# Fourteen slots instead of eight for part of a weight stream, and a new order of its units

### What does this kernel compute?

```
h      = layer_norm(x)
z      = h @ w_in                # ssm input, query latent, kv latent, rope key, two gates
attn   = latent attention: (rms(c_q) @ w_uq), (rms(c_kv) @ w_ukv), block-causal softmax, 16 heads
y      = gelu(s5_ssm(u))         # 64 groups of 64 complex states, a linear recurrence in time
ssm    = y * sigmoid(y @ w_glu)
merged = sigmoid(g_attn) * (attn @ w_proj_attn) + sigmoid(g_ssm) * (ssm @ w_proj_ssm)
h      = layer_norm(alpha * h + merged @ w_out)
q      = h @ w_pq                # then two top-16 of 128 keys for 8 heads, top-16 of the sums
out    = layer_norm(alpha * h + sum_k gate_k * gelu(h . u_tab[e_k]) * v_tab[e_k])   # 128 experts a token
```

### What was edited?

1. The order. `PLAN` is rewritten up to `mix_T`; from `out` on it is the same. The same units and the same steps stand in it. The 8 `ssm` units stand farther apart, among gates and turns; `q_lat` is spread from the first unit to unit 40; the four `kv` units, two of which stood ahead of the last carry, all come behind the four `bu` steps (units 47, 48, 51, 52); the `q_nope` units come ahead of them, `kr` behind them (unit 56). `glu` and `proj_s` stand earlier against attention, and `proj_s` is partly laid between `scores` and `probs_T`.
2. The slots. `homes()` gives each unit a slot of 14. Up to unit 49 and from unit 111 (`MORE_UNTIL`, the second peer block) only the ring's eight are used. Unit 50 is the first to take an `extra` slot (`MORE_FROM`, the count of units ahead of the last carry, 42, plus 8). Units 50 to 54 take the slots of `powers` and `u` once PE has done all carries (SP waits on `s_carry`), unit 55 that of `bbT` once PE has done all `bu` steps (`s_bu`); from unit 56 to 110 a unit takes the slot used longest ago, 14 units back. Units 111 to 118 take the slots of units 98 to 105, units 119 to 122 those of 111 to 114.
3. The gathers take the slots in the order extra, then ring, and each first waits for the last unit of its slot.
4. Two waits more on PE: `small` banks at their first two uses wait for `hT`, and `q_nope` for `q_lat_T`.

```diff
 PLAN = """
-ssm gate*4 ssm gate bb*2 ssm bb gate bb ssm turn*2 gate turn*2 gate turn*2 gate*4 turn*2 gate
-ssm*3 turn*2 gate*5 turn gate*2 turn*2 ssm turn gate*2 turn*2 gate carry*2 gate
-q_lat*4 carry*3 gate row gate*2 u_T kv carry gate*2 carry row kv carry gate*2 q_lat_T gate bu*2
-kv bu q_rope bu q_rope kv q_nope kr q_nope kr_fold q_nope cx q_nope kr_T kv_T fold q_rope_T kv_T q_abs*2
-glu q_abs glu q_abs glu*2 fold scores probs_T proj_s*2 probs_T proj_s*3 out_lat*3 proj_s out_lat proj_s
-value*4 proj_s own fold proj_a*8 gains*2 proj_a*8 mix_T out*16 norm h_T h_rep
...
+q_lat ssm gate ssm*2 bb gate q_lat gate*2 bb*2 ssm gate*2 row gate*3 bb turn gate turn*2 gate*2
+turn*4 gate turn gate*2 ssm turn gate turn*2 gate turn*2 ssm turn gate ssm gate turn gate*2 turn
+gate*3 carry gate*2 carry ssm carry*2 gate*2 carry q_lat gate carry*2 q_lat gate carry u_T q_lat_T
+q_nope*2 bu q_nope row q_nope bu gate bu*2 kv*2 q_rope gate kv cx fold kv q_rope glu*2 kr kr_fold
+kv_T glu*2 q_rope_T q_abs kv_T q_abs fold kr_T q_abs proj_s*2 q_abs proj_s*2 scores proj_s*2
+probs_T*2 out_lat*2 proj_s out_lat*2 value*4 fold proj_a*2 proj_s proj_a*2 own proj_a gains proj_a*11
+gains mix_T out*16 norm h_T h_rep peer*4 gains*2 peer*2 keys peer*3 spread peer keys peer*3 spread
...
+LAST_CARRY = next(n for n, s in enumerate(STEPS) if s == ("carry", SC - 1))
+MORE_FROM = sum(s[0] == "unit" for s in STEPS[:LAST_CARRY]) + RING
+MORE_UNTIL = UNIT[("peer", 1, 0)]
+def homes():
+    last, slots, before = [None] * SLOTS, [], []
+    for u in range(NUNIT):
+        fresh = [n for n in range(SLOTS) if last[n] is None and (n < RING or MORE_FROM <= u < MORE_UNTIL)]
+        used = sorted((last[n], n) for n in range(RING if not MORE_FROM <= u < MORE_UNTIL else SLOTS)
+                      if last[n] is not None)
+        n = fresh[0] if fresh else used[0][1]
+        slots.append(n)
+        before.append(last[n])
+        last[n] = u
+    order = sorted(range(RING, SLOTS)) + sorted(range(RING), key=lambda n: last[n])
+    return slots, before, order, last
+HOME, UNIT_BEFORE, GATHER_HOME, LAST_UNIT = homes()
...
             for u, (stage, b, p) in enumerate(UNITS):
-                if u >= RING:
-                    sp.wait_ge(s_used, u - RING + 1)
+                if UNIT_BEFORE[u] is not None:
+                    sp.wait_ge(s_used, UNIT_BEFORE[u] + 1)
+                elif HOME[u] == SLOTS - 1:
+                    sp.wait_ge(s_bu, EIGHTS)
+                elif HOME[u] >= RING:
+                    sp.wait_ge(s_carry, SC)
...
-                    sp.dma_start(ring[u % RING][:], a["stream"][n]).then_inc(s_land[u % RING], 16)
+                    sp.dma_start(unit_slot(u)[:], a["stream"][n]).then_inc(s_land[HOME[u]], 16)
...
-                elif g >= MORE:
-                    pool.wait_ge(s_used, NUNIT - RING + (g - MORE) + 1)
+                else:
+                    pool.wait_ge(s_used, LAST_UNIT[GATHER_HOME[g]] + 1)
...
                 if USE[use] >= 2:
                     pe.wait_ge(*emptied(SMALL[USE[use] - 2]))
+                else:
+                    pe.wait_ge(s_hT, KC)
...
-            needs = {("q_rope", 0): emptied(("q_lat_T", 0)), ("glu", 0): (s_y, 1), ("proj_s", 0): (s_ssm, 1),
+            needs = {("q_rope", 0): emptied(("q_lat_T", 0)), ("q_nope", 0): emptied(("q_lat_T", 0)),
...
-                    w = ring[u_count % RING]
+                    w = unit_slot(u_count)
...
-                        pe.wait_ge(s_land[u_count % RING], 16 * (u_count // RING + 1))
+                        pe.wait_ge(*landed(u_count))
```

More of the change, by code:

```diff
@@ L86 @@
 PLAN = """
-ssm gate*4 ssm gate bb*2 ssm bb gate bb ssm turn*2 gate turn*2 gate turn*2 gate*4 turn*2 gate
-ssm*3 turn*2 gate*5 turn gate*2 turn*2 ssm turn gate*2 turn*2 gate carry*2 gate
-q_lat*4 carry*3 gate row gate*2 u_T kv carry gate*2 carry row kv carry gate*2 q_lat_T gate bu*2
-kv bu q_rope bu q_rope kv q_nope kr q_nope kr_fold q_nope cx q_nope kr_T kv_T fold q_rope_T kv_T q_abs*2
-glu q_abs glu q_abs glu*2 fold scores probs_T proj_s*2 probs_T proj_s*3 out_lat*3 proj_s out_lat proj_s
-value*4 proj_s own fold proj_a*8 gains*2 proj_a*8 mix_T out*16 norm h_T h_rep
-peer*4 gains*2 peer*2 keys peer*3 spread peer keys peer*3 spread peer keys peer*2 keys
-dots spread dots spread values dots values dots values*2 norm
+q_lat ssm gate ssm*2 bb gate q_lat gate*2 bb*2 ssm gate*2 row gate*3 bb turn gate turn*2 gate*2
[5 more added lines that the diff above has]
+gains mix_T out*16 norm h_T h_rep peer*4 gains*2 peer*2 keys peer*3 spread peer keys peer*3 spread
+peer keys peer*2 keys dots spread dots spread values dots values dots values*2 norm
 """
@@ L165 @@
 SLOTS = MORE + RING
+LAST_CARRY = next(n for n, s in enumerate(STEPS) if s == ("carry", SC - 1))
[14 more added lines that the diff above has]
+HOME, UNIT_BEFORE, GATHER_HOME, LAST_UNIT = homes()
+NTH_AT = [HOME[:u + 1].count(HOME[u]) for u in range(NUNIT)]
 EARLY = {"ident": P, "fours": P, "twos": ROPE, "valid": TT, "ln_in": 2 * KC, "dskip": SC, "quarter": 4}
@@ L296, in build @@
         wd = [at(f"wd{i}", 214.5 + i, [P, PER, TO]) for i in range(2)]
-        s_land = [sem(f"unit_landed{i}") for i in range(RING)]
+        s_land = [sem(f"unit_landed{i}") for i in range(SLOTS)]
         s_used, s_small = sem("unit_used"), sem("small_result_made")
@@ L358, in part_of, with unit_slot, landed @@
             return part[PART[block] % 2]
+        slots = [*ring, *extra]
+        def unit_slot(u):
+            return slots[HOME[u]]
+        def landed(u):
+            return s_land[HOME[u]], 16 * NTH_AT[u]
         def slot(g):
-            n = g % SLOTS
-            return extra[n] if n < MORE else ring[(NUNIT + n - MORE) % RING]
+            return slots[GATHER_HOME[g % SLOTS]]
         def gathered(g):
@@ L393, in _ @@
                 elif stage == "kr":
-                    sp.dma_start(ring[u % RING][:, 0:KC * ROPE], a["kr"]).then_inc(s_land[u % RING], 16)
+                    sp.dma_start(unit_slot(u)[:, 0:KC * ROPE], a["kr"]).then_inc(s_land[HOME[u]], 16)
                 else:
-                    sp.dma_start(ring[u % RING][:], a["stream"][n]).then_inc(s_land[u % RING], 16)
+                    sp.dma_start(unit_slot(u)[:], a["stream"][n]).then_inc(s_land[HOME[u]], 16)
                     n += 1
@@ L1047, in _ @@
                       "out": lambda k: mixT[:, k, :], "peer": lambda k: hT2[:, k, :]}
-            needs = {("q_rope", 0): emptied(("q_lat_T", 0)), ("glu", 0): (s_y, 1), ("proj_s", 0): (s_ssm, 1),
+            needs = {("q_rope", 0): emptied(("q_lat_T", 0)), ("q_nope", 0): emptied(("q_lat_T", 0)),
+                     ("glu", 0): (s_y, 1), ("proj_s", 0): (s_ssm, 1),
                      ("value", 0): emptied(("out_lat", LC - 1)), ("proj_a", 0): emptied(("value", 0)),
```

### What did one profiled run look like?

The page is one execution under the profiler, slowest core; times in us unless marked ns, Lnnn a source line. Parts: engine busy times, 40 slices in busy tenths (PEclk is TensorE's granted clock), DMA queues, the critical chain, the costliest instruction groups (busy, mean ns, idle before and its releaser), DMA issues.

```text
span 630.6 us, 5635 instructions; the slowest of 8 cores (618.6 to 630.6 us)
## 1 busy us (share of the span) xinstructions
PE 414.5 (66%) x2152; PEld 158.4 (25%) x2152; DVE 221.7 (35%) x564; ACT 80.4 (13%) x152; POOL 207.4 (33%) x240
## 2 busy tenths in 40 slices
PE   0899999999999797995765657664104404503664
PEld 0534443465554334360100002332000000000000
DVE  7920100145349902000000011568999172073002
ACT  3600201113010353110010002101100000000000
POOL 0399998300005610000000000032466484286210
PEclk9988888887789989796667557776555555555555
DMA  8999996999988999999999999999999999999992
GB/s 256 340 341 343 301 335 218 304 334 340 348 247 249 298 325 337 281 340 338 343 342 345 331 349 335 348 340 327 335 342 342 338 342 322 342 340 338 341 342 85
DMA packets 28172, 200.89 MB, mean 319 GB/s; under 512 B 3273, under 2 KB 3529, under 8 KB 3826
## 3 DMA queue, kind: packets, MB, share of 16 engines
q1 hardware_dynamic: 18576, 132.10, 63.2%
q0 software_dynamic: 9216, 67.11, 31.3%
q10 hardware_dynamic: 354, 1.32, 0.7%
HBM read 200.26 MB, written 0.26 MB: 318 GB/s over the span
## 4 chain that ended last, share of the span: by engine, by line
PE 35%; DMA 31%; DVE 13%; POOL 11%; issue 8%; SPq 1%; ACT 1%; DVEq 0%; POOLq 0%; ACTq 0%
DMA ring<-in_stream 26%; PE bank L1094 9%; PE bank L1106 9%; POOL ring L649 6%; DVE junk L1023 5%; POOL extra L649 4%; PE bank L1116 3%; DMA extra<-in_experts_v,idx 2%; DMA ring<-in_experts_v,idx 2%; PE bank L1196 2%; DVE z_own L827 2%; PE bank L1088 1%; PE bank L1181 1%; PE bank L1265 1%; PE bank L1281 1%
## 5 line engine op out<-in xcount | busy, mean ns | idle before, releaser
L649 POOL DMA_INDIRECT extra<-in_experts_u,idx x18 | 27.7, 1540 | 212.0 <-DVEq L1012 186.7
L1367 PE MATMUL bank<-ring,wd 128*32 128x512 f32 x160 | 38.5, 1055 | 48.3 <-DMA ring<-in_experts_v,idx 48.3
L1106 PE MATMUL bank<-ring,hT 128*128 128x512 f32 x128 | 67.4, 691 | 1.2 <-DMA ring<-in_stream 1.2
L1094 PE MATMUL bank<-ring,hT 128*32 128x512 f32 x416 | 64.5, 733 | 5.0 <-DMA ring<-in_stream 5.0
L1367 PE MATMUL bank<-extra,wd 128*32 128x512 f32 x96 | 23.2, 1060 | 64.1 <-DMA extra<-in_experts_v,idx 64.1
L1023 DVE SCALAR_TENSOR_TENSOR junk<-ring,h_rep 128x2048 f32<-128x2048 f32 x14 | 32.1, 2292 | 41.6 <-DMA ring<-in_experts_u,idx 40.5
L1023 DVE SCALAR_TENSOR_TENSOR junk<-extra,h_rep 128x2048 f32<-128x2048 f32 x18 | 41.2, 2291 | 8.3 <-DMA extra<-in_experts_u,idx 7.5
L649 POOL DMA_INDIRECT ring<-in_experts_v,idx x20 | 36.5, 1825 | 22.2 <-issue 20.4
L1094 PE MATMUL bank<-ring,mixT 128*32 128x512 f32 x128 | 28.8, 990 | 20.2 <-DMA ring<-in_stream 20.2
L1106 PEld LDWEIGHTS bank<-ring,hT 128*128 128x128 f32 x128 | 27.5, 219 | 37.7 <-issue 36.7
L1094 PE MATMUL bank<-ring,attT 128*32 128x512 f32 x128 | 24.9, 882 | 14.8 <-DMA ring<-in_stream 14.8
(11 more groups left out here) (286 smaller groups left out, 562.0 us busy)
## 6 DMA issues: line engine op xcount, KB each, us to landing
ring<-in_stream SPq DMA_DIRECT2D x122, 1024.0 KB, 18.2
x<-in_x SPq DMA_DIRECT2D x2, 1024.0 KB, 8.1
bc_in<-in_ssm_bc SPq DMA_DIRECT2D x1, 1024.0 KB, 15.0
keysT<-in_keysT ACTq DMA_DIRECT2D x1, 1024.0 KB, 11.2
ring<-in_kr SPq DMA_DIRECT2D x1, 512.0 KB, 3.9
ring<-in_experts_v,idx POOLq DMA_INDIRECT x20, 15.2
extra<-in_experts_u,idx POOLq DMA_INDIRECT x18, 14.9
out<-res SPq DMA_DIRECT2D x1, 256.0 KB, 2.0
```

The costliest lines, as they stand in the source:

```text
L649: pool.indirect_dma_start(out=slot(g)[:], out_offset=None, in_=a["experts_" + w], in_offset=at_).then_inc(s_gath[g % SLOTS], 16)
L1094: last = pe.matmul(o, source[stage](k), w[:, 512 * j:512 * (j + 1)], start=p == 0, stop=p == parts - 1)
L1106: last = pe.matmul(o[t][:], hT[:, 4 * p + j, t * P:(t + 1) * P], w[:, 512 * j:512 * (j + 1)], start=p == 0 and j == 0, stop=p == 3 and j == 3)
L1367: last = pe.matmul(acc[0][TO * c:TO * (c + 1), :], wd[b % 2][:, i, :], slot(g)[:, 512 * c:512 * (c + 1)], start=False, stop=n == PAIRS * P ...
```

### How fast was the old version?

| | |
|---|---|
| median of 3 runs | 636.66 us (635.37 to 636.93) |
| the profiled execution | 632.52 us |
| its span on the slowest core (core 3) | 630.6 us |
| spans of the 8 cores | 629.6, 626.2, 629.7, 630.6, 626.3, 629.3, 618.6, 618.7 us |
| bytes moved by DMA, one core | 200.89 MB, mean 319 GB/s over the span |
| busy, core 3 | PE 414.5 us (66%), DVE 221.7, POOL 207.4, ACT 80.4 |

### What did the forecast say?

PE was taken to bound the kernel up to about 278 us, bytes after it. Unit 106 at 350.9 + 1.5 = 352.4 instead of 373.5 saves 21.1 us: 636.7 - 21.1 = 615.6 us, range 609 to 626.

### What happened to the run time?

Faster: a run takes 2.4% less time than it did.

The changed kernel takes 622.01 us (median of 4 runs, 621.48 to 623.31) against 636.79 for the kernel before in the same comparison (635.37 to 639.9). The ratio is 0.9763, with a 95% interval of 0.9737 to 0.979: 14.8 us less, where 21.1 were forecast. The profiled execution took 621.48 us with a span of 619.6; all eight cores lie between 616.7 and 619.6. From profile to profile it is 11.0 us (632.52 to 621.48), as the profiled execution of before stood 4 us under its median and that of after 0.5 under.

A forecast was written before the change was run, and what follows sets the result against it.

The forecast's parts named there:

- The mechanism: Up to about 278 us PE's heavy stretches leave eight slots too few to keep DMA going; afterwards bytes bound the kernel.
- The ledger of PE: Sum of PE's work and waits up to the first value unit: last carry at 160 us, value unit ending at 272.6.
- Rival B: PE reaches kv and value units later than the spare time, at clock 0.81 throughout: 619 to 625 us, chance 0.27.
- The slots: Without six extra slots, unit 70 at 272.6 holds back unit 78, due at 261; they are worth 18.6 us of lead.
- the ceiling: Earliest start of unit 106 on PE: 350.9 us by landings, 348.9 by bytes; at most 22.6 to 25 us won.
- a queue nearly empty: Loss of rate while little spare time is left in the stream: 1.5 us, putting unit 106 at 352.4.
- the working by bytes: Bytes lacking against 342 GB/s in core 3's five stages: 24.6 us, so unit 106 at 348.9.
- The step from profile to median: Median taken to stand 4.1 us above the profiled execution: 611.4 profiled, 615.6 median.
- 257 us from there on: Time from unit 106's start on PE to the span's end stays as before, 257.1 and 257.2 us on two cores.
- C: Only the early loss goes and gaps after the last carry remain: 624.8 us, range 623 to 629, chance 0.11.
- D: Stream comes earlier, but the rest is bound by the chain norm, keys, dots and gives it back: 636.7, chance 0.03.
- E: Slower: SP's wait on the last carry, if beyond 172 us, costs the stream; at 200 it gives 643.6, chance 0.03.

The follow-up runs named there:

- e4: Changed kernel with half of the products of its ssm and kv units left out: 614.08 us, ratio 0.9722 to the kernel before.
- e1: Changed kernel's new order, but with eight slots throughout: 625.08 us, ratio 0.9882 to the kernel before.
- e2: Old order of the kernel before, with the six extra slots from unit 51 to unit 110: 625.22 us, ratio 0.9889 to the kernel before.
- e7: Kernel before, old order and eight slots, with half of the products of each ssm and kv unit left out: 628.98 us, ratio 0.9861.
- the second series: Second group of follow-up runs, kernel before at 631.75 us; holds the unedited changed kernel, halved products, eleven slots and one core alone.
- the yardstick: Changed kernel run again unedited in each series: 614.24, 614.63 and 620.41 us, ratios 0.973, 0.9727 and 0.9764 to the kernel before.
- the repeats: The three unedited runs of the changed kernel, one in each later series: 614.24, 614.63 and 620.41 us.
- e6: Changed kernel's program of the last core on one core alone, the seven others idle: 539.84 us, one execution.
- the recorded run: Changed kernel, unedited, as first measured against the kernel before: 622.01 us, ratio 0.9763.
- the first repeat: Changed kernel run again unedited in the first series: 614.24 us, ratio 0.973 to the kernel before.

### Why was the prediction right, and where it was not?

**The mechanism** was in the main as forecast. PE held the stream back ahead of 278 us, and the change removed every gap of that part. e4 shows that what is left there is bytes; e1 and e2 that order and slots each remove their own holes. What the forecast didn't have is that the old order loses bytes also with PE's heavy work halved (e7). And the 21.1 us were reached in none of the four comparisons: 14.8, 18.4 and 17.1 us, and in the last a ratio of 0.9764.

**The ledger of PE** held within its ranges, or came out better. The last carry ended at 159.3 (160 forecast). At the last `bu` steps PE waited 0.46 us and a little more (2). POOL was ready ahead of `cx`, at 198.5, and PE came at 198.72 (it was to come at about 203). At the first `kv_T` the wait was 2.78 (4, between 2.5 and 4.8), at `probs_T` 2.34 (2.2 were left). Ahead of that `kv_T` DVE scaled the kv latent in 1.42 us while POOL was idle, where the same two operations had taken 2.31 beside busy POOL, and ACT's table load took 1.28 us, from 216.50 on. PE ended its first value unit at 265.88 + 8.03/4 = 267.9, not 272.6, as the clock was 0.97 where 0.82 to 0.93 had been read before; so 12 us were spare there, not 7. That clock was luck and no part of the forecast: in the second series core 0 of the yardstick had 0.81, 0.81 and 0.80 in the three stages from 60 to 200 us. Rival B needed PE at unit 70 beyond 279.6, and there it came near:

```profile
275.57 8.04 PE L1127 MATMUL bank<-ring,olT 128*32 128x128 f32 x128 [0.73 <-issue]
```

The first value unit ended at 277.6, within 2 us of the limit. The stage of 250 to 278 us still moved 343 GB/s, and the ratio was 0.9727, while eleven slots lost 7.6 us in that series. So B's mechanism is real and its condition was not met. The 0.81 that B assumed throughout stood in none of the stages from 60 to 278 us of core 3's recorded execution, whose clock was 0.88 to 0.97. In the kernel before the cores of one die did not share one clock: between 60 and 100 us cores 4 and 5 stood at 0.81 and cores 6 and 7, on the same die, at 1.00.

**The slots.** The forecast had unit 70 late by 272.6 - 261 = 11.6 us with eight slots, and the order alone came out 10.8 us above both together (625.08 - 614.24). The number is right, the working only in part: with eight slots PE ended unit 70 already at 265.3 us on core 3 and 268.0 on core 5, 4 to 7 us late, and the larger hole stands at the kv units (13th and 14th slice), which the forecast had not reckoned with eight slots. That the sum agrees is partly luck.

**The step that failed: the ceiling, "so the measured rate stands".** It said that units land at 3.10 us for each MiB in a full stream, as 64 gathers and 16 units had done before, and put unit 106 at 350.9, then 352.4. On core 3 it started at 360.8, 8.4 us later, and what followed took 1.7 us more than 257.1. Those 10.1 us are the whole miss of the profiled execution (621.5 against 611.4). In the repeats unit 106 started at 350.6 to 354.0, 352.9 to 356.9 and 356.2 to 360.3 us and the profiled executions took 612.97, 615.49 and 619.53, so the same sum came out within 1.6, 4.1 and 8.1 us of 611.4. What was mis-sized is a unit's landing in a stream that never stops: the median part of unit 106 was there at 352.0 us on core 3, near the forecast, and its last part 8.8 us later (1 to 9 us over all cores of the four runs), a rhythm that the earlier trace rows couldn't show, since the kernel before had gaps after which the parts lay closer. The DMA records split the 8.4 us in two. By the last landing of unit 106 core 3 had moved 119.7 MB, where it had been 117.8 before: 1.9 MB of later units went ahead of its slowest part, 5.6 us at 338 GB/s. The rest, some 3 us, is the rate, 335 to 339 against 342, 1% lower. The 1.5 us that I took for a queue nearly empty stood in the wrong place: the queue that is always full was the costly one.

The highest slice shown here of a run on eight cores is 351 GB/s (e2), and one core alone moves up to 425 in the same units of 1 MiB (e6), so the 342 of the working by bytes is no limit of a core by itself.

**The step from profile to median.** I added 4.1 us, since the profiled execution of before stood so much under its median. After, it stood 0.5 under it. That shifted the forecast of the median the right way for the wrong reason: without it the forecast would have been 611.4, and the miss 10.6 instead of 6.4.

**What was said to show it:** "no slice under 320 GB/s between the 2nd and the 38th" was missed in four. The 2nd has 311, which is the start; the 26th has 301, a thin moment ahead of the first gather at 399.65 us; the 27th and 30th, 318 and 317, lie in the gathers. All cores within 5 us was right (3). "257 us from there on" was missed by 1.7 us on core 3 and 3.2 on core 7; core 3 moved 331 GB/s between 420 and 600 us, and 338 before.

**A reading of rows.** The forecast lets the full rate start with the 17th slice, which is the hole of 281; it starts with the 18th. No sum hangs on it.

**The rivals.** C, that only the early loss goes, didn't happen: no gap was left. e2 removes only the late loss and e1 most of the early one, and both stop 7.4 and 7.5 us below the kernel before; that their times lie near C's 624.8 is chance, as C counted from 636.7. D and E left no trace: nothing was given back behind unit 106 beyond those 2 to 3 us, and the last carry was never near 172.

### What carries over to other kernels?

When a stream is to become gapless, take its ceiling from the slowest part of a transfer, not from the mean rate: the landing that releases the consumer is the last of sixteen (unit 106 on core 7: the last at 356.6 us, PE at 356.61), and gaps that you are about to remove may be what keeps the sixteen together (2.7 us apart before, 8.0 in the recorded run; read from records here, not shown). The rule for slots was of use here: with n slots the stream stands still if unit k is used later than unit k + n - 1 would land; do the sum for each heavy unit with the slowest clock that you have seen, since a few us decide (eleven slots cost 7.6 us where fourteen cost none, and the rule with PE's measured time gives 6 of them). And run the yardstick again in every series: the same kernel gave 614 and 622 us here.

### What did the runs show of the hardware?

- One core alone moved 413 to 425 GB/s in 22 of its 40 slices; in the stage of 300 to 350 us a core of a pair moved 335, and core 3 among eight 336 to 343. One more core is enough for the whole of the loss (one execution each for one core and for the pair).
- The same kernel on all eight cores differed by 1.3% between series (614.2 to 622.0), with core 3's DMA at a share of 0.97 to 1.00 in each stage shown from 60 us on. Over 420 to 500 us core 3 moved 327 GB/s in the recorded run and 337 in the first repeat. What differs is open.
- The 16 parts of a transfer lie further apart in a stream without gaps: between 250 and 350 us 2.7 us from first to last before, 3.6 to 8.0 after, and 1.7 on a core alone.
- The granted clock isn't the same on all cores of a die: 0.81, 0.81, 1.00 and 1.00 on cores 4 to 7 of the kernel before, between 60 and 100 us.
